# Splits of the weights, the row norm's place, and two groups of products moved between engines in a two-block transformer kernel

**Profile.** One profiled execution on the slowest core, in us unless ns is written; L12 is line 12 of the kernel. 1 busy time (PEld: TensorE's weight loads), 2 busy tenths in 40 slices (PEclk: granted clock), 3 DMA queues, 4 the chain that ended last, 5 costly groups with the idle time before them and its releaser, 6 DMA issues.

```text
span 2507.3 us, 50416 instructions
## 1 busy us (share of the span) xinstructions
PE 2368.4 (94%) x18374; PEld 2294.9 (92%) x18374; DVE 1412.1 (56%) x1968; ACT 1178.1 (47%) x1764; POOL 557.9 (22%) x589
## 2 busy tenths in 40 slices
PE   7999999999999999989999999986999999988998
PEld 7999886799999999877899989986999999987998
DVE  6556753455545556744655555467654655464553
ACT  5445533344435436433454355456654445445552
POOL 4321000043213310000332133123432123111320
PEclk9999998899999999988999999998999999988999
DMA  5554222245545544221355445533455455532553
GB/s 208 178 186 154 99 95 90 95 156 186 177 159 172 197 142 144 92 77 68 128 181 183 165 141 194 192 122 113 156 196 197 147 195 191 195 124 69 196 197 109
DMA packets 99270, 380.31 MB, mean 152 GB/s; under 512 B 10911, under 2 KB 13087, under 8 KB 99144
## 3 DMA queue, kind: packets, MB, share of 16 engines
q1 hardware_dynamic: 99144, 378.63, 44.5%
HBM read 377.52 MB, written 3.16 MB: 152 GB/s over the span
## 4 chain that ended last, share of the span: by engine, by line
PE 64%; issue 27%; DVE 3%; POOL 2%; ACT 1%; POOLq 1%; DVEq 1%; DMA 0%; ACTq 0%; SPq 0%
PE bank L564 20%; PE bank L566 20%; PE bank L565 20%; PE bank L625 1%; PE bank L626 1%; PE bank L627 1%; POOL midlo L1964 1%; POOLq L1919 1%; ACT whi L962 0%; PE bank L582 0%; POOLq L1907 0%; DVE cv L1694 0%; DVE wlo L1356 0%; DVE xlo L1367 0%; POOL reclo L1959 0%
## 5 line engine op out<-in xcount | busy, mean ns | idle before, releaser
L1356 DVE TENSOR_TENSOR wlo<-raw,whi 128x1024 fp32r<-128x1024 f32 (+1 forms) x660 | 873.2, 1334 | 531.6 <-ACT whi L962 530.9
L564 PE MATMUL bank<-xhi,wlo 128*128 128x272 f32 (+1 forms) x3392 | 984.2, 290 | 4.4 <-DVE z L1710 3.9
L566 PE MATMUL bank<-xhi,whi 128*128 128x272 f32 (+1 forms) x3392 | 978.0, 288 | 0.0
L565 PE MATMUL bank<-xlo,whi 128*128 128x272 f32 (+1 forms) x3392 | 976.0, 288 | 0.0
L962 ACT ACTIVATE whi<-raw 128x1024 fp32r<-128x1024 f32 (+1 forms) x660 | 729.1, 1117 | 494.1 <-PE bank L566 466.1
L564 PEld LDWEIGHTS bank<-xhi,wlo 128*128 128x128 f32 x3392 | 649.8, 192 | 7.8 <-issue 5.8
L566 PEld LDWEIGHTS bank<-xhi,whi 128*128 128x128 f32 x3392 | 648.8, 191 | 0.0
L565 PEld LDWEIGHTS bank<-xlo,whi 128*128 128x128 f32 x3392 | 648.1, 191 | 0.0
L564 PE MATMUL bank<-hidhi,wlo 128*128 128x272 f32 (+1 forms) x1408 | 400.5, 284 | 0.0
L566 PE MATMUL bank<-hidhi,whi 128*128 128x272 f32 (+1 forms) x1408 | 399.5, 284 | 0.0
L565 PE MATMUL bank<-hidlo,whi 128*128 128x272 f32 (+1 forms) x1408 | 399.3, 284 | 0.0
(11 more groups left out here) (319 smaller groups left out, 2662.0 us busy)
## 6 DMA issues: line engine op xcount, KB each, us to landing
raw<-ffn_gu SPq DMA_DIRECT2D x352, 512.0 KB, 3.5
raw<-ffn_down SPq DMA_DIRECT2D x128, 704.0 KB, 4.1
raw<-mix SPq DMA_DIRECT2D x120, 512.0 KB, 3.5
raw<-rec SPq DMA_DIRECT2D x28, 512.0 KB, 3.7
raw<-kv SPq DMA_DIRECT2D x16, 512.0 KB, 4.0
raw<-att SPq DMA_DIRECT2D x16, 512.0 KB, 3.8
bias_rows<-rows SPq DMA_DIRECT2D x8, 256.0 KB, 4.3
bias<-bias_rows SPq DMA_DIRECT2D x1, 1536.0 KB, 8.0
```

What stands on the lines that cost most here:

```text
L564: pe.matmul(out, wlo[:, slot, w], xh(i), start=(i == 0), stop=False)
L565: pe.matmul(out, whi[:, slot, w], xl(i), start=False, stop=False)
L566: mm = pe.matmul(out, whi[:, slot, w], xh(i), start=False, stop=(i == last))
L1356: dve.tensor_tensor(wlo[:, k, 0:cols], raw[:, k, 0:cols], whi[:, k, 0:cols].bitcast(F32), ALU.subtract).then_inc(lo_made, 1)
```

**Timings so far.**

- median of 3 runs: 2509.26 us (2508.05 to 2513.53)
- profiled execution: 2509.26 us, span 2507.3 us
- granted TensorE clock, mean: 0.964
- PE busy: 2368.4 us, 94% of the span
- DVE busy: 1412.1 us, 56%
- ACT busy: 1178.1 us, 47%
- POOL busy: 557.9 us, 22%
- HBM read: 377.52 MB, 152 GB/s over the span

**Task.**

```python
for l in range(DEPTH):                       # first block, T = 272
    h = h + 0.5 * swiglu(rms_norm(h, ffn1_norm[l]), ffn1_w_gu[l], ffn1_w_down[l])
    u = rms_norm(h, mix_norm[l])
    c_q, c_kv, k_pe, hq, hf, hi, hg, ga, gb = split_cols(u @ w_in[l], IN_SPLITS)
    y_a = mla(c_q, c_kv, k_pe, pos, q_norm[l], kv_norm[l], w_uq[l], w_ukv[l]) @ w_proj_attn[l]
    y_b = hgrn2(hq, hf, hi, hg, lbs[l], hg_norm[l]) @ w_proj_rec[l]
    merged = jax.nn.sigmoid(ga) * y_a + jax.nn.sigmoid(gb) * y_b
    h = h + merged @ w_out[l]
    h = h + 0.5 * swiglu(rms_norm(h, ffn2_norm[l]), ffn2_w_gu[l], ffn2_w_down[l])
...
for l in range(DEPTH):                       # second block, 256 columns
    x = macaron_ffn(x, ffn1_pre_g[l], ffn1_post_g[l], ffn1_w_gate[l], ffn1_w_up[l], ffn1_w_down[l])
    xn = rms_norm_2(x, mix_pre_g[l])
    if l < N_A_LAYERS:
        m = recurrent_block(xn, ...)
    else:
        m = moba_attention(q, k_blk, v_blk, k_mean, rel_bias) @ attn_w_o[j]
    x = x + rms_norm_2(m, mix_post_g[l])
    x = macaron_ffn(x, ffn2_pre_g[l], ffn2_post_g[l], ffn2_w_gate[l], ffn2_w_up[l], ffn2_w_down[l])
    if l == N_A_LAYERS - 1:
        k_blk, v_blk, k_mean = shared_kv(x, kv_norm_g, w_kv)
```

**Modification.** Four things. (1) In the first block's FFN stages (c is 0 there) `norm_sum` and `norm_back` come behind tiles 4 and 5 instead of 3 and 4, and ACT's root and DVE's inverse come behind the fourth split instead of the third. (2) In the stages of the second block (c is 16), the splits of the first two slots of the quad after next no longer stand ahead of the drains: each goes back to its place in the regular order, behind the norm and the stage's first drains. (3) In the level loop the product `kd * hk` goes from DVE to POOL, with a semaphore of its own, `kd_ready`. (4) The five squares of the latents go from ACT to POOL, which also adds them up to one buffer for `cq` and one for `ckv`, so that PE sums two buffers and not five.

```diff
@@ -355,7 +355,6 @@
         bank = [ctx.enter_context(nc.psum_tensor(f"bank{i}", [P, 512], F32)) for i in range(8)]
         NORM, BACK = 7, 128
         PAIR_BANKS = (bank[2], bank[7])
-        latent_squares = (sil[:, 0, :], sqt[:, 0, :], sqt[:, 1, :], sil[:, 1, :], acc[:, :])
 
         def const(name, n):
             return consts[:, CONST[name]:CONST[name] + n]
@@ -400,8 +399,8 @@
         sums_ready, exp_made, level_ready, level_done = sem("sums_ready"), sem("exp_made"), sem("level_ready"), sem("level_done")
         rec_done, rec_taken, rec_f, rec_hi, rec_lo = (
             sem(n) for n in ("rec_done", "rec_taken", "rec_f", "rec_hi", "rec_lo"))
-        level_taken = sem("level_taken")
-        lat_lo = sem("lat_lo")
+        kd_ready, level_taken = sem("kd_ready"), sem("level_taken")
+        lat_sq, lat_lo, lat_z = sem("lat_sq"), sem("lat_lo"), sem("lat_z")
         krot_made, qrot_made = sem("krot_made"), sem("qrot_made")
         v2_turned, v2_taken = sem("v2_turned"), sem("v2_taken")
         scores_done, max_made, probs_made, probs_normed, probs_turned, probs_taken = (
@@ -662,9 +661,9 @@
                 first_tiles(q, group, (xhi, xlo), c, inputs_ready(x))
                 for t in range(group, 2 * RING):
                     k8_tile(q + t // RING, t % RING, j + 4 if t == 7 else None, early_bank(t), (xhi, xlo), c)
-                    if t == (4 if c else 3) and main_norm:
+                    if t == 4 and main_norm:
                         input_norm(x, n, c)()
-                    if t == (5 if c else 4) and main_norm:
+                    if t == 5 and main_norm:
                         norm_back(n, c)
                 with pe.Fori(2, FFN_GU_QUADS) as b:
                     for k in range(RING):
@@ -742,14 +741,12 @@
                         pe.matmul(o[:, 2 * P:T], vtok[0:16, 2, v], dec2[0:16, i, :], start=False,
                                   stop=True).then_inc(rec_done, 1)
                     elif step == "sums":
-                        pe.wait_ge(act_took, l * len(TAKEN) + taken(KPE - 1))
+                        pe.wait_ge(lat_sq, l * 2 + 2)
                         pe.wait_ge(rec_taken, l * 4 + 4)
-                        for col, parts in enumerate([latent_squares[0:3], latent_squares[3:5]]
-                                                    + [[suf[:, hd, :]] for hd in range(4)]):
+                        for col, src in enumerate([sil[:, s, :] for s in range(2)] + [suf[:, hd, :] for hd in range(4)]):
                             for s, at_t in enumerate(token_starts(0)):
-                                for k, src in enumerate(parts):
-                                    mm = pe.matmul(bank[NORM][:, 3 * col + s:3 * col + s + 1], src[:, at_t:at_t + P],
-                                                   ones[:, 0:1], start=(k == 0), stop=(k == len(parts) - 1))
+                                mm = pe.matmul(bank[NORM][:, 3 * col + s:3 * col + s + 1], src[:, at_t:at_t + P],
+                                               ones[:, 0:1], start=True, stop=True)
                         mm.then_inc(mix_sum, 1)
                     elif step == "latent_back":
                         if i == 0:
@@ -839,6 +836,7 @@
                 if i == 0:
                     pe.wait_ge(v_taken, l * 3 + 3)
                 else:
+                    pe.wait_ge(kd_ready, l * (LEVELS - 1) + i)
                     pe.wait_ge(level_taken, l * LEVELS + i)
                 keys, qd = (kds[i % 2], qds[i % 2]) if i else (hk, hq)
                 for hd in range(HG_HEADS):
@@ -996,41 +994,32 @@
             def first_splits(q, j, n, c, main_norm=True):
 
                 for k in range(RING):
-                    if k == 3 and main_norm and c == 0:
-                        norm_std(n, c)
                     split_hi(q + 1, k, CH8, j + k + 1)
-                if c:
-                    split_hi(q + 2, 0, CH8, j + 5)
-                    if main_norm:
-                        norm_std(n, c)
                 if main_norm:
+                    norm_std(n, c)
                     norm_copy(n, c)
-                if c:
-                    split_hi(q + 2, 1, CH8, j + 6)
 
             def ffn(q, j, x, n, f, c, main_norm=True):
-                def quad(b, next_cols, first=False, begun=False):
+                def quad(b, next_cols, first=False):
                     if first:
                         first_splits(q, j, n, c, main_norm)
                     for p in range(2):
                         i = b * 2 + p
                         tile = b * RING + j + 2 * p
-                        split = not first and not (begun and p == 0)
-                        if split:
+                        if not first:
                             split_hi(b + q + 1, 2 * p, next_cols, tile + 1)
                         act.wait_ge(tile_read, tile + 1)
                         if not first:
                             act.wait_ge(hid_made, f * KF + i - 1)
                         act.activation(sil[:, p, c:T], z[:, p, c:T], ACT.Silu).then_inc(silu_made, 1)
-                        if split:
+                        if not first:
                             split_hi(b + q + 1, 2 * p + 1, next_cols, tile + 2)
                         act.wait_ge(hid_made, f * KF + i + 1)
                         at_i = bass.ds(i, 1) if not isinstance(i, int) else slice(i, i + 1)
                         act.activation(hidhi[:, at_i, c:T], z[:, 2 + p:3 + p, c:T], ACT.Copy).then_inc(hid_hi_made, 1)
 
                 quad(0, CH8, first=True)
-                quad(1, CH8, begun=c > 0)
-                with act.Fori(2, FFN_GU_QUADS - 1) as b:
+                with act.Fori(1, FFN_GU_QUADS - 1) as b:
                     quad(b, CH8)
                 quad(FFN_GU_QUADS - 1, CH11)
 
@@ -1097,7 +1086,6 @@
                             act.activation((sga if kind == "ga" else sgb)[:, m, :], z[:, t % 4, :], ACT.Tanh,
                                            scale=0.5).then_inc(act_took, 1)
                         elif kind in ("cq", "ckv"):
-                            act.activation(latent_squares[t - CQ], z[:, t % 4, :], ACT.Square)
                             act.activation(lathi[:, t - CQ, :], z[:, t % 4, :], ACT.Identity,
                                            scale=small(l, t - CQ)).then_inc(act_took, 1)
                         elif kind == "pa":
@@ -1199,7 +1187,7 @@
                 q, j, x, n, c = (REC[k] for k in "qjxnc")
                 first_splits(q, j, n, c)
                 for t in range(16):
-                    if t >= RING + 2:
+                    if t >= RING:
                         split_hi(q + 1 + t // RING, t % RING, CH8, j + t + 1)
                     act.wait_ge(tile_read, j + t + 1)
                     m = t % 8
@@ -1273,7 +1261,7 @@
             def attention():
                 q, j, x, n, c = (ATT[k] for k in "qjxnc")
                 first_splits(q, j, n, c)
-                for t in range(RING + 2, 8):
+                for t in range(RING, 8):
                     split_hi(q + 1 + t // RING, t % RING, CH8, j + t + 1)
 
                 def exponentials(hd):
@@ -1369,43 +1357,35 @@
 
             def first_splits(q, n, c, main_norm=True):
                 for k in range(RING):
-                    if k == 3 and main_norm and c == 0:
-                        norm_inv(n, c)
                     split_lo(q + 1, k, CH8)
-                if c:
-                    split_lo(q + 2, 0, CH8)
-                    if main_norm:
-                        norm_inv(n, c)
                 if main_norm:
+                    norm_inv(n, c)
                     dve.wait_ge(rstd_made, rstd_copies(n))
 
             def ffn(q, j, x, n, f, c, main_norm=True):
-                def quad(b, next_cols, first=False, begun=False, banks=(0, 1, 2, 3)):
+                def quad(b, next_cols, first=False, banks=(0, 1, 2, 3)):
                     if first:
                         first_splits(q, n, c, main_norm)
                     for p in range(2):
                         i = b * 2 + p
                         tile = b * RING + j + 2 * p
-                        split = not first and not (begun and p == 0)
                         dve.wait_ge(tile_done, tile + 1)
                         if not first:
                             dve.wait_ge(silu_made, f * KF + i - 1)
                         dve.tensor_tensor(z[:, p, c:T], bank[banks[2 * p]][:, 0:T - c], rstd[:, c:T],
                                           ALU.mult).then_inc(tile_read, 1)
-                        if split:
+                        if not first:
                             split_lo(b + q + 1, 2 * p, next_cols)
                         dve.wait_ge(tile_done, tile + 2)
                         if not first:
                             dve.wait_ge(hid_lo_made, f * KF + i - 1)
                         dve.tensor_tensor(z[:, 2 + p, c:T], bank[banks[2 * p + 1]][:, 0:T - c], rstd[:, c:T],
                                           ALU.mult).then_inc(tile_read, 1)
```

(38 more changed lines are left out.)

**Outcome.** The kernel now needs 1.2% more time.

The changed kernel took 2540.74 us (median of 4 runs, 2535.57 to 2542.91) against 2510.81 us for the kernel before beside it: a ratio of 1.0116, 95% interval 1.0096 to 1.0137, so 24 to 34 us slower. The profiled execution took 2541.36 us, its span is 2539.2 us.

The account below looks back on a forecast made before the run. TensorE (PE) was taken to bound the kernel at 94% of the span. Costs of 17 us less 6.5 us (level loop) and 3.7 us (latent sums) gave +7 us, 2516 us, range 2506 to 2524 us.

Parts of the forecast that it names:

- 17 us of cost: Delayed weight splits at stage starts in both blocks: FFN 8 and 7 us, recurrent stage 1.2 us, keys and values 0.5 us.
- 10 us given back: In the mixers: 6.5 us from products leaving DVE in the level loop and 3.7 us from fewer latent sums.
- The second block: Two splits no longer run ahead: some 2.3 us in each of three FFN stages, 7 us; recurrent 1.2, keys and values 0.5.
- The wait at the first block's FFN stages: First block's FFN stages: shifting the norm by one tile turns 1.0 us of slack into 2.0 us of waiting.
- 8 us for four stages: First block's FFN stages: 2.0 us of waiting for weights in each of four stages, 8 us of cost.
- The small terms: Second block: the recurrent stage loses 1.2 us of one low half, keys and values some 0.5 us.
- GpSimd has time for it: Level loop: GpSimd makes the product before PE asks, 12 pieces of 0.63 us less some shorter, 6.5 us saved.
- GpSimd's products slow the level loop: Level loop: risk that GpSimd's products may slow it, which gives a time of up to 2523 us.
- The latent sums: PE's sums of the latents drop from 27 to 18 products a layer, some 0.2 us each, saving 3.7 us.
- Squares moved to GpSimd cost nothing, as PE reads them much later: Latents' squares on GpSimd: no cost, because PE reads them much later.

**Why the prediction was wrong: two stages as forecast, one clock and one engine not.**

The prediction was 2516 us (2506 to 2524); the changed kernel took 2540.74 us, 30 us above the kernel before. Slower was the right side, but the sum was +7 us: 17 us of cost less 10 us given back. In the traces the changed kernel is 31.9 us behind. The main cause is that nothing was given back: the two mixers, forecast 10 us quicker, became 9.4 us slower. Their level loops, in which DVE's operations were stretched beside GpSimd's, lost 7.7 us, their attention, which ran longer at half clock, lost 7.3 us, and the shorter sums gave back 5.6 us. The second cause is that the four FFN starts of the first block cost 14.4 us instead of 8. The second block cost 8.1 us, as forecast. With the norm's place alone changed the kernel lost 17 us (13 to 21), with the second block's splits alone 10.8 us (7 to 14), with both moves to GpSimd alone 6.5 us (3.8 to 9.3). The three parts add up to 34 us, against 24 to 34 us measured together.

- **The wait at the first block's FFN stages was right.** The prediction counted 2.0 us of waiting where a low half of a weight comes after PE wants it. The trace has 2.2 us at each of the four, where before there was none.
- **Its price was not: 8 us for four stages became 14.4 us in the trace.** The term left out is TensorE's clock. Behind each of the four waits the granted clock of the changed kernel fell from full to half for 3.4 us: 0.58 on average over 48 to 52 us of the span, with 22 matmuls in it instead of 34, which costs 1.5 us more. A wait of 2.2 us so cost 3.7 us; three of the stages lost 3.8 to 3.9 us, one 2.8 us. With the norm's place alone changed, three waits of four were followed by the drop and the first was not.
- **The second block was right.** Forecast were 7 us in three FFN stages, 1.2 us in the recurrent one and 0.5 us at the keys and values; so 8.7 us; the trace of the changed kernel has 8.1 us in the whole block, that with these splits alone 8.9 us. The waits are 2.3 us each. The changed kernel's clock stayed full behind all three; with these splits alone changed it fell to half behind two of three. What decides between the two isn't shown. The small terms were off: the recurrent stage lost some 0.6 us and the stretch with the keys and values gained 0.9 us.
- **The step that failed worst: "GpSimd has time for it", so that DVE is 0.63 us shorter at each level and 6.5 us are gained.** GpSimd had the time: PE never waited for its product. But DVE, whose copies PE waits for at each level, was held up while GpSimd worked. From the mixer's root to the first product of the sums the changed kernel took 5.7 and 2.1 us more than before in the two layers, 7.7 us lost where 6.5 us were to be gained. PE's idle time there grew by 7.0 us, and PE waited 22.0 us for the masked copies instead of 15.6. Most directly it is shown by a product added on GpSimd that read constants and led nowhere: it cost 9.5 us (6 to 13) by itself, though DVE, ACT and PE had the work of before. The weight split beside it took 1.53 us instead of 1.23, and the low half of a latent (`latlo`) 1.27 to 1.55 us instead of 0.48. The prediction named this only as a risk, that GpSimd's products slow the level loop, at up to 7 us.
- **The latent sums did become shorter, as forecast.** Fewer products took 2.0 us off PE's step of sums in each layer (the latents' part ran 3.3 us before and 1.3 us after), 4.0 us for the 3.7 us of the prediction. The rest of that step has the same 24 records in both kernels; it took 4.7 us before and 2.7 us after in layer 0, because before the granted clock had fallen to half at 345.3, and 3.4 and 3.8 us in layer 1.
- **"Squares moved to GpSimd cost nothing, as PE reads them much later" failed.** With the squares alone moved the time was that of before (ratio 1.0001, 0.9991 to 1.0011), so the sums' 4 us were lost again. Their additions stretch DVE's operations (`qd` 1.24 us instead of 0.68), and PE's waits in one layer's levels rise from 7.8 to 9.8 us. The question wasn't when PE reads the squares, but what runs on DVE while they are made.
- **The two moves are worse than each by itself.** What the levels took more or less than before (us), in one trace of each kernel, and how PE's idle time in them changed:

| done by GpSimd | layer 0 | layer 1 | sum | PE idle, sum |
|---|---|---|---|---|
| the product alone | -0.7 | -1.9 | -2.6 | -1.5 |
| the squares alone | +0.9 | +0.3 | +1.2 | +3.4 |
| both, nothing else changed | +5.7 | +3.4 | +9.0 | +4.6 |
| both, in the changed kernel | +5.7 | +2.1 | +7.7 | +7.0 |
| a product that leads nowhere | +4.5 | +1.9 | +6.4 | +5.8 |

The times of the levels hold more than the idle time, as the granted clock changes in this stretch too. With the product alone moved, it ran beside a weight split in the first levels (1.78 us instead of 1.23) and beside `latlo` in the later ones. The squares keep GpSimd busy at the moment when the product could start, and so push it beside `qd` and `suf`, the operations that the next exponentials wait for. In the kernel with both moves alone, split, `qd` and `suf` took 1.46, 1.26 and 1.78 us, against 1.22, 0.68 and 0.68 before. The times fit but are less sharp: with the product alone the kernel took 4 us more than before (0.3 to 7.8), a loss that its one trace, of a quick run, doesn't contain and that stays open, and with both moves 6.5 us more (3.8 to 9.3).

That the operations hold each other up is told by the order of ends: `qd` ended 0.56 us behind the GpSimd addition beside it, GpSimd's `kd` 1.15 us behind `qd`, and `suf` 0.55 us behind `kd`, each close to what it takes from a free start (0.68, 1.28 and 0.68 us). The Trainium skill, SBUF — State Buffer, section "Who interferes with whom", says that a DVE instruction with two SBUF inputs contends with a GpSimd instruction that reads SBUF. The traces agree: `qd`, `suf`, `wlo` and `latlo`, all with two SBUF inputs, were stretched. DVE's operations on one input from PSUM and one from SBUF were not: with the product alone moved, four masked copies ran beside it in 0.70 to 0.73 us and twelve drains `z` in 0.41 to 0.44 us, as before.

The prediction has no term for the attention of the two mixers, and the changed kernel lost 7.3 us there. What was lost is clock and not waiting. The stretch from the root behind the sums to the next FFN's root (us; without the tile by which the norm's place shifts that root):

| kernel | layer 0: length, PE idle, at half clock | layer 1 |
|---|---|---|
| before | 195.1, 14.6, 39.9 | 195.0, 14.6, 39.2 |
| changed | 200.0, 14.4, 51.1 | 197.4, 14.4, 45.2 |
| norm's place alone | 197.5, 14.6, 45.2 | 197.7, 14.4, 45.8 |
| second block's splits alone | 195.1, 14.6, 39.3 | 198.2, 14.6, 46.5 |
| product alone on GpSimd | 194.5, 14.4, 39.5 | 194.9, 14.4, 39.4 |
| both moves | 200.0, 14.5, 51.1 | 200.0, 14.5, 51.2 |

PE's idle time is the same to 0.3 us, and only the time at half clock grows. In these traces a matmul of 272 columns starts 0.126 us behind the one before it at full clock and 0.227 us at half, so 1 us at half clock loses 0.44 us: 11.2 us more of it make 5.0 us (measured 4.9), 6.0 us make 2.7 (2.4). Why the clock was low for longer stays open. It happened in layer 1 of the kernel with only the second block's splits changed, whose program up to there is that of before. So such a loss can come without any change, and one trace of each kernel can't tell how much of it belongs to a change. Whether GpSimd operations that only write would leave DVE alone was not tried.

**What to carry to other kernels.**

Before work goes from DVE to an idle GpSimd, look at what DVE does at that time: if those are operations with two SBUF inputs and they lie in the loop that PE waits for, DVE can get back as longer operations what it handed over, and more if GpSimd's own queue shifts the overlap to the operations that others wait for. When a stage's start has only about 1 us of slack between a weight split and its tile, the order of root, drains and splits in the program decides, and a wait of 2 us of PE is to be priced with the clock that may drop behind it, here at 3.7 us. Price the rival term of an offload as carefully as its gain; here the two moves, forecast at -10 us, measured +6.5 us. And where the granted clock changes often, as in this attention, differences of some microseconds between single traces say little about a change elsewhere.

**What the runs showed of the hardware that was not expected.**

- Behind a wait of PE of 2.2 to 2.3 us, with a full stream of matmuls before and after it, the granted clock went to half for 3.4 us in nine cases of fourteen: four of four in the first block of the changed kernel, three of four with the norm's place alone, none of three in the second block of the changed kernel, two of three with the second block's splits alone.
- A DVE operation of 272 elements (`latlo`, 0.48 us alone) took 2.58 us beside a GpSimd product of 1024 elements that itself takes 2.4 us: it ended 0.3 us behind the product.
- A GpSimd product is held up as well: 512 elements took 1.28 us when it started ahead of its DVE neighbour and 1.74 us when a two-input DVE operation was already under way.
